# Routing's slot products in rounded fp32, placed between the steps of the shared expert

## What was changed

The one-hot buffers become float32r, and VectorE and ScalarE write them so. The eight products of a tile move into a function `slots_of`, which is called between the shared expert's steps: tiles 0 to 2 after `gate_up(2)`, tiles 3 and 4 after `turn_down(1)`, tiles 5 to 8 after `turn_down(2)`, which stood at the very end before. ScalarE's `numbered(t)` calls are interleaved with its shared-expert evictions in the same way; before, all nine stood after `evict(1)`. The values in the one-hots are 0, 1 and small row numbers. VectorE's program is not changed.

```diff
-        oh_p = [place(f"oh_p{j}", 160 + 4 * j, [P, TOPK, P]) for j in range(OH)]
-        oh_b = [place(f"oh_b{j}", 172 + 5 * j, [P, TOPK, NBLK]) for j in range(OH)]
+        oh_p = [place(f"oh_p{j}", 160 + 4 * j, [P, TOPK, P], F32R) for j in range(OH)]
+        oh_b = [place(f"oh_b{j}", 172 + 5 * j, [P, TOPK, NBLK], F32R) for j in range(OH)]
...
-                act.activation(oh_b[t % OH][:, :, :], oh_b[t % OH][:, :, :], ACT.Copy,
+                act.activation(oh_b[t % OH][:, :, :], oh_b[t % OH][:, :, :].bitcast(F32), ACT.Copy,
                                scale=c("ids")[:, t:t + 1]).then_inc(oh_b_ids, 1)
...
             evict(0)
+            numbered(0)
+            numbered(1)
             gated(2)
+            numbered(2)
             turned(1)
+            numbered(3)
+            numbered(4)
             evict(1)
-            for t in range(T9):
-                numbered(t)
+            numbered(5)
             turned(2)
+            numbered(6)
+            numbered(7)
             evict(2)
+            numbered(8)
...
+            def slots_of(t):
+                pe.wait_ge(oh_p_made, t + 1)
+                pe.wait_ge(oh_b_ids, t + 1)
+                for k in range(TOPK):
+                    last = pe.matmul(ps[:, 0, 0:NBLK], oh_p[t % OH][:, k, :], oh_b[t % OH][:, k, 0:NBLK],
+                                     start=(t == 0 and k == 0), stop=(t == T9 - 1 and k == TOPK - 1))
+                last.then_inc(tok_mm, 1)
...
             gate_up(2)
+            slots_of(0)
+            slots_of(1)
+            slots_of(2)
             turn_down(1)
-            for t in range(T9):
-                pe.wait_ge(oh_p_made, t + 1)
-                pe.wait_ge(oh_b_ids, t + 1)
-                for k in range(TOPK):
-                    last = pe.matmul(ps[:, 0, 0:NBLK], oh_p[t % OH][:, k, :], oh_b[t % OH][:, k, 0:NBLK],
-                                     start=(t == 0 and k == 0), stop=(t == T9 - 1 and k == TOPK - 1))
-                last.then_inc(tok_mm, 1)
+            slots_of(3)
+            slots_of(4)
+            turn_down(2)
+            for t in range(5, T9):
+                slots_of(t)
             pe.wait_ge(over_made, 1)
             pe.matmul(ps[0:1, 3, NE:NE + OVER], c("ones", NE)[:, 0:1], over_c[:, 0:OVER], start=True, stop=True
                       ).then_inc(over_mm, 1)
-            turn_down(2)
```

## The computation

```python
def moe_ffn(h, lw):
    x = h.reshape(-1, h.shape[-1])
    idx, wts = route(x, lw['router_w'], lw['router_bias'])
    routed = routed_experts(x, idx, wts, ...)
    shared = (silu(x @ shared_w_gate) * (x @ shared_w_up)) @ shared_w_down
    return routed + shared

def routed_experts(...):
    dest = pstart[e_s] + arange(a) - start[e_s]       # slot of each (row, expert) pair
    tok_p = full((n_rows,), t).at[dest].set(t_s)      # slot -> row
    ...
```

## Baseline

| what | value |
| --- | --- |
| measured, median of 3 | 1811.39 us |
| profiled execution, span | 1803.0 us |
| TensorE matmul busy | 1672.9 us (93%) |
| VectorE busy | 1132.6 us (63%) |
| ScalarE busy | 888.3 us (49%) |
| GpSimd busy | 654.7 us (36%) |
| line L2229, expert matmuls, share of the chain that ended last | 29% |
| line L1885, slot products, 144 instructions | 22.0 us busy |

### Its profile

The page is one execution under the profiler, slowest core; times in us unless marked ns, Lnnn a source line. Parts: engine busy times, 40 slices in busy tenths (PEclk is TensorE's granted clock), DMA queues, the critical chain, the costliest instruction groups (busy, mean ns, idle before and its releaser), DMA issues.

```text
span 1803.0 us, 25610 instructions
## 1 busy us (share of the span) xinstructions
PE 1672.9 (93%) x8473; PEld 1204.3 (67%) x8474; DVE 1132.6 (63%) x1511; ACT 888.3 (49%) x1325; POOL 654.7 (36%) x555
## 2 busy tenths in 40 slices
PE   4999999589998898688999999999999999999997
PEld 3555555323356667366888888888888888888843
DVE  2355575541235556566777777777777777777746
ACT  1011111232336455136666776667676667676633
POOL 0056676300000000104555555555555555555410
PEclk8999999689999999789999999999999999999999
DMA  9688866677771113647998999989999989998874
GB/s 331 211 285 285 274 207 212 233 222 237 233 238 63 68 53 156 258 159 277 312 302 292 303 300 310 310 288 308 307 303 311 291 305 314 304 318 285 276 225 183
DMA packets 151909, 457.38 MB, mean 254 GB/s; under 512 B 29592, under 2 KB 39794, under 8 KB 126169
## 3 DMA queue, kind: packets, MB, share of 16 engines
q1 hardware_dynamic: 111097, 368.08, 55.7%
q0 software_dynamic: 30720, 69.83, 17.0%
q10 hardware_dynamic: 9960, 17.83, 2.9%
HBM read 403.40 MB, written 86.54 MB: 272 GB/s over the span
## 4 chain that ended last, share of the span: by engine, by line
PE 56%; DVE 2%; ACT 1%; issue 0%; DMA 0%; ACTq 0%; POOLq 0%; DVEq 0%
PE ps L2229 29%; PE ps L2246 15%; PE ps L2215 5%; PE ps L2534 2%; PE ps L2552 1%; PE ps L2253 1%; PE ps L1885 1%; PE ps L1856 1%; PE ps L1840 0%; DMA xg<-h_d,tokb 0%; DVE sums L1941 0%; DVE pairs L1908 0%; DVE gsc L1911 0%; ACT hT L2496 0%; DVE left L1931 0%
## 5 line engine op out<-in xcount | busy, mean ns | idle before, releaser
L2229 PE MATMUL ps<-hi_gu,xT_hi 128*128 128x512 f32 x768 | 309.5, 403 | 0.0
L2274 DVE TENSOR_TENSOR lo_gu<-raw_gu,hi_gu 128x1024 fp32r<-128x1024 f32 x256 | 304.3, 1221 | 4.5
L2229 PE MATMUL ps<-hi_gu,xT_lo 128*128 128x512 f32 x768 | 301.1, 392 | 0.0
L2229 PE MATMUL ps<-lo_gu,xT_hi 128*128 128x512 f32 x768 | 299.4, 390 | 0.0
L2168 ACT ACTIVATE hi_gu<-raw_gu 128x1024 fp32r<-128x1024 f32 x256 | 260.8, 1064 | 0.0
L2127 POOL DMA_INDIRECT acc_d<-yb,tokb x96 | 227.9, 2374 | 43.8 <-ACT yb L2182 24.9
L2108 POOL DMA_INDIRECT xg<-h_d,tokb x96 | 101.4, 1056 | 388.3 <-PE ps L2215 343.9
L602 PE MATMUL ps<-w_in_sb,hT 128*128 128x512 f32 x512 | 223.7, 594 | 1.1 <-ACT hT L466 1.1
L446 POOL TENSOR_TENSOR prod<-kring,qbc 128x512 f32<-128x512 f32 x128 | 158.8, 1270 | 177.1 <-DMA kring<-in_cache_k 119.2
L2182 ACT ACTIVATE yb<-ps,wslot 128x1024 f32<-128x1024 f32 x96 | 107.0, 1115 | 137.4 <-PE ps L2246 137.4
L602 PEld LDWEIGHTS ps<-w_in_sb,hT 128*128 128x128 f32 x512 | 95.9, 190 | 117.6 <-issue 116.3
(11 more groups left out here) (343 smaller groups left out, 2601.8 us busy)
## 6 DMA issues: line engine op xcount, KB each, us to landing
raw_gu<-in_expert_w_gate SPq DMA_DIRECT2D x64, 1024.0 KB, 8.6
raw_gu<-in_expert_w_up SPq DMA_DIRECT2D x64, 1024.0 KB, 12.1
raw_dn<-in_expert_w_down SPq DMA_DIRECT2D x64, 1024.0 KB, 7.6
kring<-in_cache_k SPq DMA_DIRECT2D x128, 256.0 KB, 3.2
vring<-in_cache_v SPq DMA_DIRECT2D x128, 256.0 KB, 3.1
adaw<-in_ada_w ACTq DMA_DIRECT2D x7, 2048.0 KB, 12.7
adaw<-in_ada_w SPq DMA_DIRECT2D x5, 2048.0 KB, 15.9
w_in_sb<-in_w_in SPq DMA_DIRECT2D x4, 2048.0 KB, 19.2
```

The source lines that it names most:

```text
L2229: last = pe.matmul(ps[:, 2 + b % 2, :].rearrange("p (a f) -> p a f", a=2), x[b % 2][:, k, :], w[:, :, k * F:(k + 1) * F], start=(k == 0 an ...
L2274: dve.tensor_tensor(lo_cut(n, u), raw_cut(n, u), hi_cut(n, u).bitcast(F32), ALU.subtract).then_inc(lo_made, 1)
```

## Expected

The row table was taken to bound the kernel, since the expert loop waits for it. Table 9.6 us earlier, less 1 us for colder transposes, leaves 8.6 us: 1811.4 - 8.6 = 1802.8 us, range 1799.5 to 1811.8.

## Measured

About level: a run takes 0.44% less time than it did.

The changed kernel took 1799.16 us (median of six runs, 1794.75 to 1804.64); the kernel before took 1807.64 us (median of six runs, 1806.05 to 1811.45; three of them are those named ahead of the prediction). The ratio is 0.9956 with an interval of 0.994 to 0.9972: 8.5 us less by the medians. The forecast was 8.6 us less, counted from the 1811.39 us that the runs of before had given until then.

What follows compares the result with a forecast made beforehand.

Steps and rivals of the forecast that it cites:

- The table bounds the kernel here, and what it gains arrives at the end: Ahead of the expert loop: nothing there starts before the row table, so its gain, 9.6 us, should arrive at the end.
- A tile of products would cost about 0.9 us in place of 2.2 us: Slot products on TensorE: in the rounded format each is bounded by its weight load near 0.11 us, about 0.9 us a tile.
- The strongest way to the other side: Slot products: at 160 columns the rounded format may be no cheaper, a tile stays at 2.2 us, time about 1811.5 us.
- The queue of TensorE, step by step: First products to table: tile 4 done near 792.5 us, `turn_down(2)` near 797.6, table about 802.7 instead of 812.3.
- 1 us off because `turn_down(2)` no longer stands behind the table: During the gather: TensorE is no longer kept warm, so its first transposes run at the lower clock, costing 1 us.
- The time itself: Whole kernel: 1811.4 - 8.6 = 1802.8 us, range 1799.5 to 1811.8; chance of faster by over 0.3% 0.56.

## Review

### Why the prediction was right, and where it was off

The main cause of the measured gain is that the row table, which the whole expert loop waits for, comes 9.4 us earlier, 27.45 instead of 36.86 us after the first one-hot. Only the two halves of the change together do that. With the new order alone, in plain fp32, the kernel took 1806.27 us against 1808.29 us; with the rounded format alone, in the old order, 1807.87 us against 1808.29 us; with both, 1799.16 us against 1807.64 us. In the traces, one execution each, from the first one-hot to the end, the order alone gained 2.39 us and the format alone 1.19 us, together 8.50 us.

- **The table bounds the kernel here, and what it gains arrives at the end.** This held for the change: 9.41 us at the table, 8.61 us at the first expert matmul, 8.50 us at the end of the span.
- **A tile of products would cost about 0.9 us in place of 2.2 us.** This held. Plain fp32 took two instructions for each product of 160 columns; the rounded format takes one, and the eight weight loads of a tile took 0.97 us, one starting every 0.11 us. In plain fp32 and the new order, four tiles took 8.71 us. The strongest way to the other side, that the rounded format is no cheaper at 160 columns, fell with this one measurement. The run of the new order in plain fp32 shows what that world would have cost: 34.47 us to the table and 1806.27 us.
- **The queue of TensorE, step by step.** On the time axis of the profile before, it was foreseen with tile 4 done near 792.5 us, the last step of the shared expert (`turn_down(2)`) near 797.6 and the table at 802.7. Moved back by the 4.9 us that the profiled execution ran late, the trace has about 792.7, 797.9 and 802.9. That is closer than the steps inside deserve, and in part luck. The step of the shared expert before it, `turn_down(1)`, was taken at about 5 us with its turn through ScalarE, as at full clock; its matmuls alone took 5.40 us instead of 3.70, at a granted clock of 0.64 (as a share of full speed) in that stretch. Most of that was made up because tiles 0 to 2 were done about 0.7 us earlier than foreseen (785.5 us foreseen, 784.8 in the trace on the same count).
- **1 us off because `turn_down(2)` no longer stands behind the table, so TensorE falls to the lower clock while the gather runs.** This held, a little smaller: the first transposes took 1.97 us at a granted clock of 0.50 instead of 1.16 us at 1.00, and 0.80 us of the gain were lost between the table and the first expert matmul. In all five traces the first transposes to the first expert matmul take 5.7 us where `turn_down(2)` stands behind the table and 6.52 us where it does not. Keeping the step there would not have paid, though. With the change's products and this step behind the table again, the transposes took 1.04 us, but the step itself ran mostly at half clock, 6.54 us, and held up the gathered rows: the first expert matmul came 0.58 us later although the table was 0.86 us earlier.
- **The time itself.** The sum was taken from 1811.39 us, the median of the three runs known then; all six runs of before gave 1807.64 us. The 8.6 us forecast and the 8.5 us measured agree; the gain at the table (9.6 us forecast, 9.41 measured) and the loss behind it (1 and 0.80) were both a little too large, and the two errors nearly cancel. But 1802.8 us was 3.6 us above the median of 1799.16 us, which lies 0.3 us under the range's lower end of 1799.5 us. The term that was off is the starting point, and the range left too little room for it: the kernel before alone varied by 5.4 us in those six runs.

The interaction is the lesson. In the new order and plain fp32, TensorE never waited long: two `turn_down` steps and nine tiles of 2.2 us were its whole queue, and the chain to the table ran on TensorE. In the old order and the rounded format, TensorE waited: it started 14 us after the first one-hot, and from the fifth tile on it followed VectorE, one tile every 2.5 us. Each half removes one limit and meets the other.

### What to carry to other kernels

When work is moved into the gaps of another queue and made cheaper at once, cost both halves alone before you trust the sum: here 2.4 and 1.2 us alone (in the traces; 2.0 and 0.4 us by the timed medians) became 8.5 us together, because the cheap products had no use for their speed until they could start early, and the early start had no room until they were cheap. A gain at the point that everything waits for counts only up to the next thing that the same engine does there: the rounded format alone won 3.15 us at the table and lost 2.14 of them to a shared-expert step that now ran at half clock. For a forecast of half a per cent, give the range room for the starting time as well as for the change.

### What the runs showed of the hardware

- **What a product of 160 columns costs.** In the rounded format 512 columns take 5.49 / 24 = 0.229 us; 160 columns at that rate would be 0.07 us, but the products follow each other at 0.11 us. The Trainium skill, "TensorE: Matmul & The Clock Gate", section "LDWEIGHTS (loading the stationary operand)", prices a weight load by its columns over 1.2, by which an estimate for the 128 columns here is 107 ns. The trace's 0.11 us at full clock agrees. At a granted clock of 0.50, in the old order with the rounded format, 32 products took 7.09 us, 0.22 us each, twice that, and there the measurement decides. That the loads are the limit is read from the agreement at full clock and was not isolated by a run; a fixed least cost of a rounded product would look the same.
- **Cheaper work ran at the lower clock.** With the rounded format in the old order, TensorE had no work for 2.9 us ahead of the first product. Then four tiles ran one behind the other (7.09 us busy of 7.20) and five more came one every 2.5 us. The granted clock was 0.50 (1.2 GHz) from 796.2 to 816.0 us, through the dense stretch too; a tile that came alone took 1.96 us. In plain fp32 and the same order, behind a wait of the same length, the granted clock was 0.59 from 790.0 to 794.2 us and 1.00 (2.4 GHz) from there to the table. In plain fp32 and the new order it was 1.00 from 782.0 us up to the table at 817.5 us.
- **VectorE slowed beside GpSimd.** In the changed kernel, while GpSimd multiplied for the shared expert, one `oh_b` took 2.01 us instead of 1.48 and the `oh_p` behind it 1.74 us instead of 1.22; GpSimd's product took 1.85 us instead of 0.72:

```profile
788.00 2.01 DVE L2020 TENSOR_TENSOR oh_b<-const,dst_b 128x1280 fp32r<-128x1280 f32 x1
788.74 1.85 POOL L1771 TENSOR_TENSOR h<-sg,gu_sb 128x256 f32<-128x256 f32 x1
...
789.93 1.74 DVE L2023 TENSOR_TENSOR oh_p<-const,dst_p 128x1024 fp32r<-128x1024 f32 x1
```

  The Trainium skill, "SBUF — State Buffer", section "SBUF: two separate sides", says that VectorE, where its instruction has two inputs in SBUF, and GpSimd, where its reads SBUF, hold one pair of ports in turn, for a whole instruction each. The trace agrees: GpSimd's product, begun during the one-hot, ended 0.58 us after it, where such a product alone takes 0.72 us. It cost VectorE about 1 us over the two instructions, neither of which lies on the chain that ended last, and the forecast had left it out.
